# Depthwise convolution in a Conformer layer: one of four channel blocks moved from GpSimd to TensorE, as products with diagonals

## The diff under test

Block 3 of the convolution is no longer computed by ScalarE and GpSimd. ScalarE makes, for each of the 31 taps, a 128 x 128 diagonal matrix with the tap's coefficients (identity times a coefficient per partition), in a ring of sixteen that lies in the first 1024 columns of `oproj`, where `u` and its gate are no longer needed. TensorE multiplies each diagonal with the 256 shifted columns of `uT`, as fp32 products that accumulate in bank 0; ScalarE then adds the bias on the way out. Sixteen products stand behind the scores, fifteen behind the first two turns of the exponentials. GpSimd has no program any more. The turns of q and k move from behind the tenth unit to behind the ninth, the banks of the scores, turns and the convolution change, and all of TensorE's `keep_warm` products of this stage up to the convolution's turns are gone (3 + 1 + 2 of 512 columns).

```diff
-TAP_RING = 8
-ACT_TAPS = (1, 4, 9, 15, 21, 27, TAPS)
+PE_BLOCK = 3
+DIAGS = 16
+DIAG_CUT = (0, 3, 6, 9, 11, 13, DIAGS)
...
-        O_OUT = (0, 4)
+        O_OUT = (1, 4)
+        O_SCORE = ((2, 3), (4, 5, 6, 7))
+        O_TURN = (2, 3, 4, 5, 6, 7)
+        CONV_BANK = 0
+        CONV_TURN = (3, 0)
+
+        def diagonal(k):
+            k = k % DIAGS
+            return oproj[:, k // 8, k % 8 * P:(k % 8 + 1) * P]
...
+            def diagonals(k0, k1):
+
+                for k in range(k0, k1):
+                    if k >= DIAGS:
+                        act.wait_ge(S["conv_p"], k - DIAGS + 1)
+                    act.activation(diagonal(k), ident, ACT.Copy, scale=conv[:, PE_BLOCK, k:k + 1]).then_inc(S["dg_set"], 1)
+
             for g in range(G_OIN, G_OOUT):
                 hi_static(g + RING)
+                if g == G_OOUT - 1:
+                    for i in range(4):
+                        act.wait_ge(S["ot_tr"], i + 1)
+                        part, t = i // 2, i % 2
+                        act.copy(oqkT[:, 4 * part:4 * part + 4, t * P:(t + 1) * P],
+                                 ps[:, 4 + i, :].rearrange("p (k s) -> p k s", k=4)).then_inc(S["ot_ev"], 1)
...
-                    for k in range(*ACT_TAPS[g - G_OIN - 4:g - G_OIN - 2]):
-                        if k >= TAP_RING:
-                            act.wait_ge(S["conv_p"], k - TAP_RING + 1)
-                        act.activation(tap_out[:, k % TAP_RING, :], uT[:, POOL_BLOCK, k:k + SEQ], ACT.Copy,
-                                       scale=conv[:, POOL_BLOCK, k:k + 1]).then_inc(S["tap_mul"], 1)
+                    diagonals(*DIAG_CUT[g - G_OIN - 4:g - G_OIN - 2])
...
+            o_exp(0)
+            diagonals(DIAGS, TAPS)
+            o_turned(0)
+            o_turned(1)
+            o_exp(1)
+            act.wait_ge(S["conv_p"], TAPS)
+            act.activation(cv[:, PE_BLOCK, :], ps[:, CONV_BANK, 0:SEQ], ACT.Identity,
+                           bias=conv[:, PE_BLOCK, TAPS:TAPS + 1]).then_inc(S["c3_ev"], 1)
+            for i in range(2, 6):
+                o_turned(i)
...
-        @block.gpsimd
-        def _(pool):
-            conv_start(pool, (POOL_BLOCK,), S["conv_p"])
-            acc = cv[:, POOL_BLOCK, :]
-            for k in range(1, TAPS):
-                pool.wait_ge(S["tap_mul"], k)
-                pool.wait_ge(S["conv_p"], k)
-                pool.tensor_tensor(acc, acc, tap_out[:, k % TAP_RING, :], ALU.add).then_inc(S["conv_p"], 1)
...
-            keep_warm(3, 7)
-            pe.wait_ge(S["oi_ev"], 5 * T)
-            pe.wait_ge(S["u_ev"], T)
-            for i in range(4):
-                part, t = i // 2, i % 2
-                turn4(4 + i, lambda b: oproj[:, t, (2 + part) * C + b * P:(2 + part) * C + (b + 1) * P], S["ot_tr"])
-            keep_warm(1, 3)
+                if q == 8:
+                    pe.wait_ge(S["oi_ev"], 4 * T)
+                    pe.wait_ge(S["u_ev"], T)
+                    for i in range(4):
+                        part, t = i // 2, i % 2
+                        turn4(4 + i, lambda b: oproj[:, t, (2 + part) * C + b * P:(2 + part) * C + (b + 1) * P], S["ot_tr"])
             pe.wait_ge(S["ot_ev"], 4)
             pe.wait_ge(S["bias_l"], 1)
...
+            def conv_taps(k0, k1):
+                for k in range(k0, k1):
+                    pe.wait_ge(S["dg_set"], k + 1)
+                    pe.matmul(ps[:, CONV_BANK, 0:SEQ], diagonal(k), uT[:, PE_BLOCK, k:k + SEQ],
+                              start=k == 0, stop=k == TAPS - 1).then_inc(S["conv_p"], 1)
...
+            pe.wait_ge(S["oi_ev"], 5 * T)
+            pe.wait_ge(S["uz"], 1)
+            conv_taps(0, DIAGS)
             o_turn(0)
             o_turn(1)
+            conv_taps(DIAGS, TAPS)
             o_values(0)
-            keep_warm(2, 7)
             for i in range(2, 6):
                 o_turn(i)
 
             pe.wait_ge(S["conv_d"], 3 * TAPS)
-            pe.wait_ge(S["conv_p"], TAPS)
-            for t in range(T):
-                turn4(6 + t, lambda i: cv[:, i, t * P:(t + 1) * P], S["ct_tr"])
+            pe.wait_ge(S["c3_ev"], 1)
+            for t in range(T):
+                turn4(CONV_TURN[t], lambda i: cv[:, i, t * P:(t + 1) * P], S["ct_tr"])
```

More of the change, by code:

```diff
@@ L60 @@
 TAP_CUT = (1, 3, 5, 8, 20, 24)
-POOL_BLOCK = 3
-TAP_RING = 8
-ACT_TAPS = (1, 4, 9, 15, 21, 27, TAPS)
+PE_BLOCK = 3
+DIAGS = 16
+DIAG_CUT = (0, 3, 6, 9, 11, 13, DIAGS)
 RAW = 6
@@ L201, in trunk @@
                 po = sb("po", [P, HEADS * 3 * P], F32, tmp)
-                tap_out = po[:, D:D + TAP_RING * SEQ].rearrange("p (k s) -> p k s", s=SEQ)
                 with ExitStack() as tmp2:
@@ L291, in trunk @@
             "f_silu f_ufree f_tr f_hi f_lo f_add "
-            "oi_ev u_mul u_tr u_ev cw_tr conv_d conv_p tap_mul ct_tr ct_bn ct_sd cn_done cb_tr c_act c_hi c_lo "
+            "oi_ev u_mul u_tr u_ev cw_tr conv_d conv_p dg_set c3_ev ct_tr ct_bn ct_sd cn_done cb_tr c_act c_hi c_lo "
             "rel_rv bias_m bias_h bias_l ot_tr ot_ev o_sc o_mx o_ex o_tr o_tev o_pv o_norm od_tr od_hi od_lo oo_add uz "
@@ L431, in _ @@
             sp_.wait_ge(S["out_st"], 16 * T)
[L433 to L439, removed]
         Z_BANK = (0, 4, 2)
@@ L663, in _ @@
                         act.wait_ge(S["u_ev"], T)
-                        act.wait_ge(S["uz"], 1)
-                    for k in range(*ACT_TAPS[g - G_OIN - 4:g - G_OIN - 2]):
-                        if k >= TAP_RING:
-                            act.wait_ge(S["conv_p"], k - TAP_RING + 1)
-                        act.activation(tap_out[:, k % TAP_RING, :], uT[:, POOL_BLOCK, k:k + SEQ], ACT.Copy,
-                                       scale=conv[:, POOL_BLOCK, k:k + 1]).then_inc(S["tap_mul"], 1)
-            for i in range(4):
-                act.wait_ge(S["ot_tr"], i + 1)
-                part, t = i // 2, i % 2
-                act.copy(oqkT[:, 4 * part:4 * part + 4, t * P:(t + 1) * P],
-                         ps[:, 4 + i, :].rearrange("p (k s) -> p k s", k=4)).then_inc(S["ot_ev"], 1)
+                    diagonals(*DIAG_CUT[g - G_OIN - 4:g - G_OIN - 2])
             def o_exp(t):
@@ L679, in o_exp, with o_turned @@
                 for s in range(HEADS):
-                    src = ps[:, 0 if t == 0 else 2:, :].rearrange("p b c -> p (b c)")[:, s * n_k:(s + 1) * n_k]
+                    src = ps[:, O_SCORE[t][0]:, :].rearrange("p b c -> p (b c)")[:, s * n_k:(s + 1) * n_k]
                     act.activation(po[:, off + s * n_k:off + (s + 1) * n_k], src, ACT.Exp,
                                    bias=o_nm[:, t, s:s + 1], accum_out=o_sum[:, t, s:s + 1]).then_inc(S["o_ex"], 1)
-            for t in range(T):
[L685 to L690, removed]
+            def o_turned(i):
+                act.wait_ge(S["o_tr"], i + 1)
+                act.copy(poT[:, i * C:(i + 1) * C], ps[:, O_TURN[i], :]).then_inc(S["o_tev"], 1)
+            o_exp(0)
[8 more added lines that the diff above has]
+                o_turned(i)
             act.wait_ge(S["ct_bn"], T)
@@ L1082, in o_max @@
                 dve.wait_ge(S["o_sc"], t + 1)
-                src = ps[:, 0:2, :] if t == 0 else ps[:, 2:6, :]
+                src = ps[:, O_SCORE[t][0]:O_SCORE[t][-1] + 1, :]
                 dve.tensor_reduce(o_nm[:, t, :], src.rearrange("p b (h k) -> p (b h) k", k=P * (t + 1)), AX, ALU.max,
@@ L1117, in _ @@
                         last.then_inc(S["u_ev"], 1)
-                    conv_start(dve, range(3), S["conv_d"])
+                    dve.wait_ge(S["u_ev"], T)
+                    dve.wait_ge(S["uz"], 1)
+                    for b in range(PE_BLOCK):
+                        dve.tensor_scalar(cv[:, b, :], uT[:, b, 0:SEQ], conv[:, b, 0:1], conv[:, b, TAPS:TAPS + 1],
+                                          ALU.mult, ALU.add).then_inc(S["conv_d"], 1)
                 if q >= 4:
@@ L1130, in _ @@
                 dve.wait_ge(S["ct_tr"], t + 1)
-                link(dve.bn_stats(bn6[:, t, :], ps[:, 6 + t, :]))
+                link(dve.bn_stats(bn6[:, t, :], ps[:, CONV_TURN[t], :]))
                 dve.bn_aggr(bn2[:, t, :], bn6[:, t, :]).then_inc(S["ct_bn"], 1)
@@ L1135, in _ @@
             for t in range(T):
-                dve.tensor_scalar(cn[:, t, :], ps[:, 6 + t, :], bn2[:, t, 0:1], brs[:, t:t + 1],
+                dve.tensor_scalar(cn[:, t, :], ps[:, CONV_TURN[t], :], bn2[:, t, 0:1], brs[:, t:t + 1],
                                   ALU.subtract, ALU.mult).then_inc(S["cn_done"], 1)
@@ L1610, in _ @@
                         turn4(4 + t, lambda i: oproj[:, t, i * P:(i + 1) * P], S["u_tr"])
-            keep_warm(3, 7)
-            pe.wait_ge(S["oi_ev"], 5 * T)
-            pe.wait_ge(S["u_ev"], T)
-            for i in range(4):
-                part, t = i // 2, i % 2
-                turn4(4 + i, lambda b: oproj[:, t, (2 + part) * C + b * P:(2 + part) * C + (b + 1) * P], S["ot_tr"])
-            keep_warm(1, 3)
+                if q == 8:
[4 more added lines that the diff above has]
```

(9 more changed lines are left out.)

## The program it belongs to

```python
def odd_mixer(h, w_in, conv_w, conv_b, ln_g, ln_b, rel_table, w_out):
    c_val, c_gate, qd, kd, vd = _split(h @ w_in, ODD_SPLITS)      # five times 512 columns
    u = c_val * jax.nn.sigmoid(c_gate)
    c = lax.conv_general_dilated(u, conv_w[:, None, :], padding=[(30, 0)],
        feature_group_count=512) + conv_b                         # depthwise, 31 taps, causal
    c = jax.nn.silu(layernorm(c, ln_g, ln_b))
    od = chunk_rel_attention(heads(qd), heads(kd), heads(vd), rel_table)   # 8 heads of 64
    return concatenate([c, od]) @ w_out
```

## The kernel as it stood

| what | value |
|---|---|
| time, median of 3 runs | 1588.58 us (1583.65 to 1589.87) |
| profiled execution, its own time | 1582.89 us |
| its span in the profile | 1581.0 us, granted TensorE clock 0.97 of full |
| busy: TensorE, VectorE, ScalarE, GpSimd | 92%, 62%, 53%, 2% |
| VectorE's taps from 398.7 us, six | 5.26 us |
| end of the tenth projection unit | 413.8 us |
| q and k turned on TensorE, evicted by ScalarE | 417.3 to 419.3 us, 418.8 to 420.8 us |
| scores on TensorE | 420.9 to 431.3 us |
| exponentials of tile 0, of tile 1 on ScalarE | 437.2 to 439.9 us, 444.2 to 447.9 us |
| four turns of the tile 1 exponentials on TensorE | 449.6 to 451.6 us |
| first product of the output projection | 462.1 us |
| granted TensorE clock, 408 to 431.3, 431.3 to 440, 440 to 449 us | 1.00, 0.57, 0.50 |
| weight loads between 406 and 462 us | DMA share 0.00 to 0.02 |

### Profiler output for the unedited kernel

How to read it: one execution, slowest core, us unless ns; L and a number is a source line. 1 busy time by engine, 2 the same in 40 slices (tenths; PEclk the granted TensorE clock), 3 DMA queues, 4 the chain that set the end, 5 groups by cost and what they waited for, 6 DMA issues and landing times.

```text
span 1581.0 us, 22307 instructions
## 1 busy us (share of the span) xinstructions
PE 1459.2 (92%) x7971; PEld 1219.4 (77%) x7972; DVE 973.8 (62%) x830; ACT 841.3 (53%) x819; POOL 29.5 (2%) x35
## 2 busy tenths in 40 slices
PE   8988999999879999999898999989999999898895
PEld 6767888878667768888667999979999767676673
DVE  5644555546987999987996100011001998997897
ACT  5564544335644888776786000010003788787784
POOL 0000000000600000000000000000000000000000
PEclk9999999999978999999999899999999999999998
DMA  9431555546006899999999588758877999999994
GB/s 341 166 107 53 184 171 178 186 133 242 28 10 218 308 394 396 381 372 321 336 395 372 193 290 284 249 164 277 286 266 246 347 394 398 377 398 393 339 396 191
DMA packets 184429, 426.17 MB, mean 270 GB/s; under 512 B 8197, under 2 KB 11445, under 8 KB 184279
## 3 DMA queue, kind: packets, MB, share of 16 engines
q1 hardware_dynamic: 184278, 423.86, 74.8%
HBM read 422.77 MB, written 1.06 MB: 268 GB/s over the span
## 4 chain that ended last, share of the span: by engine, by line
PE 71%; ACT 9%; issue 8%; DVE 6%; DMA 4%; DVEq 1%; ACTq 0%; SPq 0%
PE ps L1799 19%; PE ps L1746 9%; PE ps L1752 9%; PE ps L1348 7%; PE ps L1350 7%; PE ps L1349 7%; ACT whi L494 5%; DVE wlo L845 3%; DMA raw<-in_od_exp_down_dram 3%; PE ps L1749 2%; PE ps L1837 2%; PE ps L1390 1%; DVE cv L1092 1%; PE ps L1806 1%; ACT e_a L769 1%
## 5 line engine op out<-in xcount | busy, mean ns | idle before, releaser
L845 DVE TENSOR_TENSOR wlo<-raw,whi 128x2048 fp32r<-128x2048 f32 x315 | 716.5, 2291 | 200.6 <-ACT whi L494 195.4
L494 ACT CAST whi<-raw 128x2048 fp32r<-128x2048 f32 x315 | 601.6, 1912 | 267.3 <-PE ps L1350 165.8
L1746 PE MATMUL ps<-whi,g_hi 128*128 128x512 f32 x672 | 208.3, 432 | 24.5 <-ACT e_a L769 14.8
L1799 PE MATMUL ps<-g_w,raw 128*128 128x136 f32 x1680 | 211.8, 285 | 12.9 <-issue 12.9
L1799 PEld LDWEIGHTS ps<-g_w,raw 128*128 128x128 f32 x1680 | 206.6, 196 | 13.7 <-issue 13.4
L1752 PE MATMUL ps<-wlo,g_hi 128*128 128x512 f32 x672 | 185.6, 398 | 4.0 <-DVE wlo L845 4.0
L1746 PEld LDWEIGHTS ps<-whi,g_hi 128*128 128x128 f32 x672 | 123.5, 192 | 74.4 <-issue 28.4
L1752 PEld LDWEIGHTS ps<-wlo,g_hi 128*128 128x128 f32 x672 | 127.2, 190 | 36.6 <-DVE wlo L845 5.8
L1261 DVE TENSOR_TENSOR ea_w<-ps,e_a 128x1024 f32<-128x1024 f32 x14 | 17.1, 1225 | 177.9 <-PE ps L1806 177.9
L796 ACT ACTIVATE e_a<-ps 128x1024 f32<-128x1024 f32 x14 | 14.3, 1024 | 190.8 <-PE ps L1806 190.8
L1799 PE MATMUL ps<-ea_w,raw 128*128 128x136 f32 x840 | 102.0, 279 | 0.0
(11 more groups left out here) (302 smaller groups left out, 1876.5 us busy)
## 6 DMA issues: line engine op xcount, KB each, us to landing
raw<-in_od_exp_gate_dram SPq DMA_DIRECT2D x112, 1024.0 KB, 7.2
raw<-in_od_exp_up_dram SPq DMA_DIRECT2D x112, 1024.0 KB, 7.3
raw<-in_od_exp_down_dram SPq DMA_DIRECT2D x112, 1024.0 KB, 9.4
raw<-in_ev_w_in_dram SPq DMA_DIRECT2D x12, 1024.0 KB, 11.5
raw<-in_ev_ffn_gate_dram SPq DMA_DIRECT2D x11, 1024.0 KB, 5.1
raw<-in_ev_ffn_up_dram SPq DMA_DIRECT2D x11, 1024.0 KB, 5.1
raw<-in_ev_ffn_down_dram SPq DMA_DIRECT2D x11, 1024.0 KB, 4.9
raw<-in_od_w_in_dram SPq DMA_DIRECT2D x10, 1024.0 KB, 5.1
```

The costliest lines, as they stand in the source:

```text
L494: act.copy(whi[:, r, :], raw[:, s, :]).then_inc(hi_done, 1)
L845: dve.tensor_tensor(wlo[:, r, :], raw[:, s, :], whi[:, r, :].bitcast(F32), ALU.subtract).then_inc(lo_done, 1)
L1746: pe.matmul(dst, a_hi, b_hi, start=first, stop=False)
L1799: ins = pe.matmul(dst, w_, a_, start=start, stop=True, skip_group_check=True)
```

## Timing with the edit

Change in run time: +0.98%.

The changed kernel took 1601.78 us (median of 4, 1596.52 to 1606.36) against 1586.12 us before: ratio of the times 1.0098, 95% interval 1.0053 to 1.0142. The forecast was 1579.6 us, faster by 0.57%. In a second set of runs, beside other kernels, the ratio was 1.0096 (1.0062 to 1.0130).

What follows compares the result with a forecast made beforehand. VectorE was taken to set the stage's end; without GpSimd's adds it ends near 441 us, and with TensorE's added products and turns the transposes start at 443.7 instead of 452.45 us, 8.8 us saved: 1579.6 us, between 1575 and 1586.

Steps and rivals of the forecast that it cites:

- GpSimd's additions slow VectorE: VectorE's convolution taps: 0.89 us each beside GpSimd's adds, 0.40 without; removing the adds saves 11.8 us on 24 taps.
- 31 products in 8.7 us: Added on TensorE in the convolution stage: 31 fp32 products of 256 columns, at most 0.28 us each, 8.7 us.
- Clock at 1.00 through the scores: TensorE's scores ahead of the new products: still 10.3 us, starting near 420 and ending near 430.3 us.
- its rival: Half clock in the new stage: products 17 us, turns doubled, end near 455 us, 1591 us; over 0.5% slower got 0.04.
- The rest follows rigidly: Behind the convolution stage: weight loads stand still waiting for buffers, so the 8.8 us saved there carries to the end.

## Looking back

### Why the forecast of a gain failed

**What slowed the kernel.** Two things. The changed kernel took 15.7 us more. In its own stage the change loses 4.9 us of that, about a third, because TensorE's clock fell to half and because the products cost more than I took. In the expert stage behind it, where the edit changes nothing, it loses 9.2 us, in a second trace 9.0 (from ScalarE's casts of the weights, compared one by one), and this goes with the length of TensorE's program: ahead of the expert loop it is 101 recorded instructions longer, and TensorE then stands 5.24 and 5.38 us at two of the loop's jumps back where the kernel before does not. Padding the kernel before with 100 TensorE instructions in an idle gap, with nothing else changed, gave 1599.23 us, 0.61% above it, and cost 10.0 us in the expert stage. Taking the turns of q and k back and lengthening the program to 249 instructions above the kernel before gave 1579.92 us, 0.52% below it, with all products on TensorE.

**GpSimd's additions slow VectorE: right.** The prediction read 0.89 us for a tap beside GpSimd and 0.40 without. After the change all taps take 0.40, and with the additions alone taken away the stretch from the convolution's first operation to its turns shrank from 62.0 to 51.5 us. The Trainium skill, page "SBUF — State Buffer", section "Who interferes with whom", says that a VectorE instruction with two SBUF inputs contends with a GpSimd instruction that reads SBUF; by that rule, taps and additions are such a pair, and the 0.89 and 0.40 us agree.

**31 products in 8.7 us: wrong.** They take 13.8 us at clock 1.00 (7.18 + 6.64 us, measured with the turns put back) and 16.4 us in the changed kernel. The term came from a row of scores with 256 columns, "x4" in 1.13 us, read as four products of 0.28 us. It is two: each fp32 product is recorded as two instructions, as the code of `scores` (two heads in a bank) would have told; the three `keep_warm` products, recorded as six, show the same. By that row a product of 256 columns is 0.56 us; one with a diagonal took 0.44. The Trainium skill, page "FP8 and Floating Point Precision", section "TensorE Precision Notes", gives four passes for true fp32; the kernel's fp32r products of 512 columns start 0.23 us apart, so, with one pass for each of those, four passes over 256 columns would be about 0.47 us, an estimate 7% above the measured 0.44. With 13.8 us in its sum the forecast would have been 3.7 us of gain in the stage instead of 8.8. The kernels with the turns put back and with five products in the gap, both at full clock, gained 4.3 and 4.5.

**Clock at 1.00 through the scores: wrong.** The prediction named half clock as its rival, but had it fall only behind the scores, in the products and turns: 1591 us, and more than 0.5% slower, which got 0.04, only if the output projection was caught as well. It fell ahead of the scores. (The 16.4 us of the products are near the rival's 17 by luck: 17 was twice 8.7, and at full clock they take 13.8.) The change removes the four filling products around the turns and puts the turns ahead of the tenth unit, so nothing stands between that unit and the scores, and TensorE is idle for 4.0 us while ScalarE casts a weight tile and evicts q and k. The clock was 0.50 from the end of that gap on, for 24 us. The scores took 18.8 us instead of 10.3. The prediction had the gap in its own sum (the tenth unit's end 2 us later, the scores from 420 us) and didn't ask what the gap would do. Five products of 512 columns in it kept the clock at 1.00 and cut the stage from 68.5 to 57.5 us. Moving the turns alone, with GpSimd still at work, made the clock fall in the same way and left the stage at 62.0 us, since the slow VectorE hid it; the one run took 1587.22 us, within the 1580.61 to 1596.13 us of the kernel before. So the two halves of the change fit badly. The one takes away the slow VectorE that the other needs as cover.

**"The rest follows rigidly": wrong, and the largest part.** The prediction took what the stage gains or loses as the change of the whole time, since the weight loads stand still there. They do, but the code behind it moves. The table has TensorE's stand at the second expert, by recorded TensorE instructions ahead of the loop (matmuls and weight loads; an fp32 product is two of each), counted from the kernel before. Its third column is the start of a packet of the DMA queue "instruction" (below), counted from the end of the last product ahead of the jump:

| TensorE instructions more | idle there, us | packet starts, us | kernel |
|---|---|---|---|
| -16 | none | -5.0 | before, turns moved alone |
| 0 | none | -5.0 | kernel before |
| 0 | none | -5.0 | before, GpSimd's additions left out |
| 100 | 5.26 | 2.0 | before, padded |
| 101 | 5.24, 5.24 | 2.0, 2.0 | changed kernel, two traces |
| 117 | 5.73 | 2.5 | changed, turns back |
| 121 | 5.55 | 2.3 | changed, five products in the gap |
| 149 | 2.86 | -0.4 | changed, twelve products in the gap |
| 249 | 0.19 | -5.0 | changed, turns back, lengthened |

Behind each stand of over 5 us the clock is at 0.50 for some microseconds; together this put the changed kernel 7.4 us further behind at the second expert, in both of its traces, and 1 to 3 us near 1350 us. Smaller steps follow at other experts, and between 854 and 1210 us about 5 us come back; the sum is the 9.2 and 9.0 us above, and with the 4.9 us of the stage 14 of the 15.7 us. The table shows that the length decides, whatever the instructions are and whether the stage ends early or late.

That the time goes into fetching code can be read from the DMA rows. In the changed kernel's trace the queue has 131 packets, 2.15 MB in all, so about 16 KB each (first row), and exactly one starts inside the stand from 625.9 to 631.2 us, between 627.8 and 628.0 us (second row, of these 0.2 us):

```profile
q8 instruction: 131, 2.15, 0.5%
```

```profile
q8 instruction: 1, 0.02, 32.9%
```

It takes 1.05 us, and TensorE goes on 2.2 us after its end, in all six traces with a stand of over 2 us. In the four others the packet starts 5.0 us ahead of the last product's end, and TensorE waits for nothing or for 0.19 us. No row names the engine that the queue serves, and what sets the packet's start is not shown. The Trainium skill, page "Runtime: NRT & Kernel Launch", section "Instruction fetch mechanics", says that instructions are fetched in blocks of 16 KiB, 256 instructions, and that a taken branch to a target outside the buffered blocks stalls on a fetch. The size of the packets and their place in the stands agree. By that rule the stand should depend on where the loop's ends lie within blocks and come back every 256 instructions; no stand at 0 and next to none at 249 agrees, though a full second period was not tried.

**What stays open.** The kernel with five products in the gap and the one with the lengthened program have nearly the same stage (57.5 and 57.7 us), and their ratios to before differ by 0.9%, some 14 us. Their traces are 8.9 us apart (spans of 1585.1 and 1576.2 us), 7.6 of it in the expert stage; the rest of the 14 us I didn't find. Short falls of the clock differ from trace to trace. Some lie ahead of the stage, where none of these kernels was changed: the second trace of the changed kernel reaches the convolution at 401.45 us instead of 392.88, after a further stretch at 0.50 from 134 us on, and the traces with twelve products in the gap, with the turns moved alone and with the padding show it too. So the spans of single traces can't be compared to a few microseconds; the lengths of a stage can.

### What to carry to other kernels

Before work goes to TensorE, count how many products a row holds (an fp32 product is two recorded instructions) and look for gaps that the new order opens ahead of the longest run of products: here 4.0 us of idle cost 8.5 us of slower scores. Once the engine that hid such costs is made faster, they are on the path. And where a loop with jumps follows, a change of a hundred instructions ahead of it can cost or hide as much as the change itself (here 0.6%): look at the "issue" waits at the loop's jumps before and after, and pad the program to compare two versions fairly.

### What the runs showed of the hardware

- TensorE's stand at a jump back of its loop goes from none to 5.7 us and back to 0.2 us as its program ahead of the loop grows by 0, 117 and 249 instructions; 100 instructions whose result is not used made a kernel 0.61% slower.
- Where TensorE stands at the second expert, a 16 KB packet of the DMA queue "instruction" starts between 0.4 us ahead of the jump and 2.5 us behind it, and TensorE goes on 2.2 us after the packet's end (six traces); where it doesn't, the packet started 5.0 us ahead of the jump.
- After 4.0 us of idle the granted clock stayed at 0.50 for 24 us in two traces, through 18.7 us of score products with TensorE busy, and came back at 446 us within the first sixteen products with diagonals. In the same trace it had stayed at 1.00 through the idle gap itself.
- An fp32 product of 256 columns takes 0.44 us at clock 1.00, one of 512 columns 0.87 us.
